# NSA compression with 64-row weight halves and value products head by head, in a two-block transformer kernel on one Trainium2 core

### Which function is being tuned?

```python
def compress(t, w, pe):
    blocks = t[:, win_idx] + pe                       # B, 15, 32, 64
    return blocks.reshape(B, n_cmp, NSA_CMP_LEN * D) @ w   # (15 x 2048) @ (2048 x 64)

k_cmp = compress(kc, cmp_w[0], cmp_pe[0])
v_cmp = compress(vc, cmp_w[1], cmp_pe[1])
s_cmp = jnp.einsum('bthd,bcd->bhtc', q, k_cmp).astype(jnp.float32) * scale
p_cmp = masked_softmax(s_cmp, cmp_mask)
o_cmp = jnp.einsum('bhtc,bcd->bthd', p_cmp.astype(v_cmp.dtype), v_cmp)
...
o = (g[:, :, 0, :, None] * o_cmp + g[:, :, 1, :, None] * o_sel + g[:, :, 2, :, None] * o_win)
```

### Which lines change?

The compression weights are stored as 64 rows x 32 places instead of 128 rows x 16 pairs of places, and come as two chunks (keys, values) of 64 x 2048. The transposed input is made once, by four transposes, in partitions 0 to 63. The windows hold the raw values in 15 of 16 columns and the position term in the 16th (copies in place of additions). The product has the weights (64 x 64) as its stationary side and the windows (64 x 16) as the moving one, 32 products for the keys and then 32 for the values. VectorE adds the 16th column of the result to the other 15; two more transposes bring the results into the former form, which adds a turn to each engine's `compress` generator. In `t_values` all products of one head are issued before those of the next.

```diff
@@ t_compress
-        c = t.chunk("cmp", l)
-        wv = c.raw.rearrange("p (s m d) -> p s m d", s=2, m=16)
+        w2 = [t.chunk("cmp", l, s) for s in range(2)]
         b = t.take("B", "cmp in", l)
...
         for s, c0 in ((0, RQ + 256), (1, VV)):
             for q in range(2):
-                at = slice(256 * s + 128 * q, 256 * s + 128 * q + 128)
-                for h in range(2):
-                    m = t.mm(ps[64 * h:64 * h + 64, b, at], self.Z(q, c0, 64), self.C("ident"), True, True)
+                m = t.e.transpose(ps[0:64, b, 256 * s + 128 * q:256 * s + 128 * q + 128], self.Z(q, c0, 64),
+                                  self.C("ident"))
...
-        t.wait_ge(*t.at("landed", c.key))
-        for m_ in range(16):
-            for s in range(2):
-                m = t.mm(ps[32 * s:32 * s + 15, b, 0:64], V.G[:, s, m_, :], wv[:, s, m_, :], m_ == 0, m_ == 15)
+        for s in range(2):
+            wcv = w2[s].raw.rearrange("p (m d) -> p m d", m=32)
+            t.wait_ge(*t.at("landed", w2[s].key))
+            for m_ in range(32):
+                m = t.mm(ps[0:64, b, 16 * s:16 * s + 16], wcv[:, m_, :], V.G[:, s, m_, :], m_ == 0, m_ == 31)
+            m.then_inc(*t.up(f"full{b}" if s else "pe"))
+            t.mark("used", w2[s].key)
+        yield
+        b = t.take("B", "cmp kv", l)
+        t.wait_ge(*t.empty("cmp", l))
+        t.wait_ge(*t.free(b))
+        for s in range(2):
+            m = t.e.transpose(ps[0:15, b, 64 * s:64 * s + 64], V.kvc[:, s, 0:15], self.C("ident")[0:64, 0:64])
         m.then_inc(*t.up(f"full{b}"))
@@ v_compress
+        v.cp(V.kv_, pc[:, :, 15]).then_inc(*v.up("dve"))
+        v.wait_ge(*v.last)
+        for s in range(2):
+            m = v.ts(V.kvc[:, s, 0:15], pc[:, s, 0:15], V.kv_[:, s:s + 1], None, ALU.add)
+        m.then_inc(*v.up(f"free{b}"))
+        yield
@@ g_compress
-            for h in range(2):
-                at = slice(64 * h, 64 * h + 64)
-                for hh in range(2):
-                    src = V.kcT[at, 256 * s + 16 * hh:256 * s + 16 * hh + 240]
-                    pe = self.K("pe", 32 * l + 16 * s + 8 * hh, 8)[at, :]
-                    m = g.tt(V.G[at, s, 8 * hh:8 * hh + 8, :], src.rearrange("p (w m h) -> p h m w", m=8, h=2)[:, h],
-                             pe.unsqueeze(2).broadcast_to([64, 8, 15]), ALU.add)
+            src = V.kcT[:, 256 * s:256 * s + 256]
+            g.cp(V.G[:, s, :, 15], self.K("pe", 64 * l + 32 * s, 32)[0:64, :])
+            for hh in range(2):
+                m = g.cp(V.G[:, s, 16 * hh:16 * hh + 16, 0:15],
+                         src[:, 16 * hh:16 * hh + 240].rearrange("p (w m) -> p m w", m=16))
@@ t_values
-        for c0, pair in ((0, (0, 1)), (256, (2, 3))):
-            ops = [paths(h) for h in pair]
-            for i in range(len(ops[0])):
-                for e in range(2):
-                    l_, r_, q0 = ops[e][i]
-                    m = t.mm(self.ps[64 * e:64 * e + 64, b, c0 + q0:c0 + 256], l_, r_, i == 0, i == len(ops[0]) - 1)
+        for h in range(4):
+            lo, c0, ops = 64 * (h % 2), 256 * (h // 2), paths(h)
+            for i, (l_, r_, q0) in enumerate(ops):
+                m = t.mm(self.ps[lo:lo + 64, b, c0 + q0:c0 + 256], l_, r_, i == 0, i == len(ops) - 1)
@@ layout
-    d["wcmp"] = np.ascontiguousarray(a["nsa_cmp_w_2"].reshape(2, 2, 16, 2, 64, 64).transpose(0, 3, 4, 1, 2, 5)
-                                     ).reshape(2, P, 2048)
+    d["wcmp"] = np.ascontiguousarray(a["nsa_cmp_w_2"].reshape(2, 2, 32, 64, 64).transpose(0, 3, 1, 2, 4)
+                                     ).reshape(2, 64, 4096)
```

More of the change, by code:

```diff
@@ L28 @@
            cc=(168, 8), ps=(176, 4), cw=(180, 12), sgw=(192, 512), plw=(704, 512),
-           rw=(1216, 320), gq=(1536, 4), gkv=(1540, 2), pe=(1542, 64))
-NCOL = 1606
+           rw=(1216, 320), gq=(1536, 4), gkv=(1540, 2), pe=(1542, 128))
+NCOL = 1670
 ROW = dict(qkg=(0, 640), sgg=(640, 512), sgb=(1152, 512), rb=(1664, 40), fb=(1704, 8),
@@ L290, in source @@
     if name == "cmp":
-        return t_in["wcmp"][at[0]], "raw"
+        return part(t_in["wcmp"][at[0]], at[1]), "raw"
     if name == "mla":
@@ L1955, in views2 @@
         V.cT = self.s2[:, 0:768].rearrange("p (i n) -> p i n", i=3)
-        V.kct, V.vct, V.kr = V.cmpb[:, 40:56], V.cmpb[0:15, 64:128], V.cmpb[0:15, 128:256]
+        V.kvc = V.cmpb[0:64, 0:32].rearrange("p (s c) -> p s c", s=2)
+        V.kv_, V.kct, V.vct, V.kr = V.cmpb[0:64, 32:34], V.cmpb[:, 40:56], V.cmpb[0:15, 64:128], V.cmpb[0:15, 128:256]
         V.pcp = V.cmpb[:, 256:376].rearrange("p (t h c) -> p t h c", t=2, h=4)
         V.pcT = V.cmb[0:15, :].rearrange("p (h n) -> p h n", h=4)
-        V.kcT = V.mzb[:, 1024:1536]
-        V.G = V.pbs[1][:, 0:480].rearrange("p (s m c) -> p s m c", s=2, m=16)
+        V.kcT = V.mzb[0:64, 1024:1536]
+        V.G = V.pbs[1][0:64, 0:1024].rearrange("p (s m c) -> p s m c", s=2, m=32)
         V.sgl = self.lf[:, 24:48].rearrange("p (t n) -> p t n", t=2)
@@ L2330, in t_compress @@
         t.wait_ge(*t.free(b))
-        t.wait_ge(*t.at("landed", c.key))
-        for m_ in range(16):
-            for s in range(2):
-                m = t.mm(ps[32 * s:32 * s + 15, b, 0:64], V.G[:, s, m_, :], wv[:, s, m_, :], m_ == 0, m_ == 15)
+        for s in range(2):
[11 more added lines that the diff above has]
+            m = t.e.transpose(ps[0:15, b, 64 * s:64 * s + 64], V.kvc[:, s, 0:15], self.C("ident")[0:64, 0:64])
         m.then_inc(*t.up(f"full{b}"))
-        t.mark("used", c.key)
         yield
         b = t.take("B", "cmp k", l)
-        t.wait_ge(*t.empty("cmp", l))
+        t.wait_ge(*t.empty("cmp kv", l))
         t.wait_ge(*t.free(b))
@@ L2367, in a_compress @@
         a.wait_ge(*a.full("cmp in", l))
-        a.ac(V.kcT, ps[:, b, :]).then_inc(*a.up(f"free{b}"))
+        a.ac(V.kcT, ps[0:64, b, :]).then_inc(*a.up(f"free{b}"))
+        yield
         yield
@@ L2393, in v_compress @@
         b = v.bank("cmp", l)
+        pc = ps[0:64, b, 0:32].rearrange("p (s c) -> p s c", s=2)
         v.wait_ge(*v.at("used", ("z", l, 5, 1)))
         v.wait_ge(*v.full("cmp", l))
+        v.cp(V.kv_, pc[:, :, 15]).then_inc(*v.up("dve"))
[3 more added lines that the diff above has]
+        m.then_inc(*v.up(f"free{b}"))
+        yield
+        b = v.bank("cmp kv", l)
+        v.wait_ge(*v.full("cmp kv", l))
         v.cp(V.kr[:, 0:64], ps[0:15, b, 0:64])
         v.cp(V.kr[:, 64:128], ps[0:15, b, 0:64])
-        v.cp(V.vct, ps[32:47, b, 0:64]).then_inc(*v.up(f"free{b}"))
+        v.cp(V.vct, ps[0:15, b, 64:128]).then_inc(*v.up(f"free{b}"))
         v.wait_ge(*v.at("path exp", l))
@@ L3259, in layout @@
     put("gkv", cols(a["mla_kv_norm_g_2"]))
-    put("pe", a["nsa_cmp_pe_2"].reshape(2, 2, 16, 2, 64).transpose(3, 4, 0, 1, 2).reshape(P, 64))
+    put("pe", a["nsa_cmp_pe_2"].transpose(3, 0, 1, 2).reshape(64, 128))
     d["colp"] = colp
```

### Where does the old version spend its time?

The page is one execution under the profiler, slowest core; times in us unless marked ns, Lnnn a source line. Parts: engine busy times, 40 slices in busy tenths (PEclk is TensorE's granted clock), DMA queues, the critical chain, the costliest instruction groups (busy, mean ns, idle before and its releaser), DMA issues.

```text
span 1776.5 us, 24285 instructions
## 1 busy us (share of the span) xinstructions
PE 1626.5 (92%) x10110; PEld 1376.7 (77%) x10110; DVE 806.1 (45%) x1502; ACT 727.3 (41%) x1044; POOL 518.8 (29%) x186
## 2 busy tenths in 40 slices
PE   5999889998898999979999778999899998779997
PEld 4756767787896777868888667999788886679996
DVE  2723678634666785253342453222343523632221
ACT  3324377533336674342223333444422233344442
POOL 1200035431000453333000045655431000456553
PEclk8989989999998999989999988999999999989999
DMA  9577379865624798424334133555444332335550
GB/s 387 203 258 271 125 269 347 306 251 206 225 96 190 287 350 309 161 72 153 132 110 166 57 137 115 190 190 181 133 159 144 130 143 72 119 119 202 190 189 25
DMA packets 46621, 327.28 MB, mean 184 GB/s; under 512 B 5424, under 2 KB 5424, under 8 KB 8752
## 3 DMA queue, kind: packets, MB, share of 16 engines
q1 hardware_dynamic: 46512, 325.73, 51.0%
HBM read 324.66 MB, written 1.05 MB: 183 GB/s over the span
## 4 chain that ended last, share of the span: by engine, by line
PE 77%; DVE 15%; ACT 4%; DMA 2%; POOL 1%; issue 1%; DVEq 0%; SPq 0%; ACTq 0%; POOLq 0%
PE ps L201 26%; PE ps L204 16%; PE ps L206 16%; PE ps L205 16%; DVE lo L212 5%; DMA raw<-in_wmod 2%; ACT hi L209 1%; PE ps L2486 1%; DVE xn L212 1%; DVE ar L212 1%; POOL lo L212 1%; DVE hTl L212 1%; DVE gl L212 1%; DVE big L220 1%; DVE st L220 1%
## 5 line engine op out<-in xcount | busy, mean ns | idle before, releaser
L212 POOL TENSOR_TENSOR lo<-raw,hi 128x2048 fp32r<-128x2048 f32 (+2 forms) x92 | 425.8, 4639 | 662.1 <-ACT hi L209 662.1
L209 ACT ACTIVATE hi<-raw 128x2048 fp32r<-128x2048 f32 (+2 forms) x216 | 396.0, 1863 | 33.4 <-PE ps L206 19.0
L212 DVE TENSOR_TENSOR lo<-raw,hi 128x2048 fp32r<-128x2048 f32 (+1 forms) x124 | 337.6, 2740 | 118.4 <-ACT hi L209 118.3
L201 PE MATMUL ps<-hT,raw 128*128 128x256 f32 x1024 | 231.4, 382 | 0.0
L201 PEld LDWEIGHTS ps<-hT,raw 128*128 128x128 f32 x1024 | 191.0, 190 | 29.5 <-issue 4.0
L204 PE MATMUL ps<-hTh,hi 128*128 128x256 f32 x640 | 184.7, 289 | 9.9 <-POOL hTl L212 5.1
L205 PE MATMUL ps<-hTl,hi 128*128 128x256 f32 x640 | 183.6, 287 | 0.0
L206 PE MATMUL ps<-hTh,lo 128*128 128x256 f32 x640 | 183.5, 287 | 0.0
L204 PE MATMUL ps<-hi,gh 128*128 128x512 f32 x320 | 132.0, 412 | 13.3 <-DVE lo L212 13.2
L204 PEld LDWEIGHTS ps<-hTh,hi 128*128 128x128 f32 x640 | 125.5, 196 | 11.7 <-POOL hTl L212 5.9
L204 PE MATMUL ps<-hi,hTh 128*128 128x512 f32 (+3 forms) x320 | 119.8, 374 | 15.4 <-DVE hTl L212 10.5
(11 more groups left out here) (280 smaller groups left out, 2674.7 us busy)
## 6 DMA issues: line engine op xcount, KB each, us to landing
raw<-in_wgu SPq DMA_DIRECT2D x64, 1024.0 KB, 4.8
raw<-in_wmod SPq DMA_DIRECT2D x48, 1024.0 KB, 5.4
raw<-in_wdn SPq DMA_DIRECT2D x32, 1024.0 KB, 4.8
raw<-in_wgt SPq DMA_DIRECT2D x32, 1024.0 KB, 4.9
raw<-in_wup SPq DMA_DIRECT2D x32, 1024.0 KB, 4.8
raw<-in_wdown SPq DMA_DIRECT2D x32, 1024.0 KB, 5.1
raw<-in_wz SPq DMA_DIRECT2D x12, 1024.0 KB, 5.0
raw<-in_wbr SPq DMA_DIRECT2D x8, 1024.0 KB, 5.8
```

Of the source, the lines that this page charges most:

```text
L201: return self.e.matmul(o, l, r, start=first, stop=last)
L209: return self.e.activation(o, a, f, **kw)
L212: return self.e.tensor_tensor(o, a, b, op)
```

### How long did it take before?

| what | value |
|---|---|
| median of 3 runs | 1779.73 us (1778.27 to 1781.2) |
| the profiled execution's own time | 1778.27 us |
| its span | 1776.5 us |
| mean granted TensorE clock | 0.956 |
| TensorE busy / VectorE / ScalarE / GpSimd | 92% / 45% / 41% / 29% |
| mixers' stage of the second block | 842 to 1045 us and 1338 to 1541 us |

### What was predicted before the run?

TensorE, busy 92% of the span, was taken as the bound. Terms of +9.85 us a layer without the clock and +5 for it made +14.85, +29.7 in two layers on 1778.27: 1808 us, range 1792 to 1818.

### Faster or slower?

The kernel now needs 1.8% more time.

The changed kernel takes 1808.18 us (median of four runs, 1801.62 to 1813.25) beside 1779.00 us (1771.84 to 1781.2) of the kernel before on the same chip. The ratio is 1.0175, with a 95% interval of 1.0147 to 1.0203: 26 to 36 us slower. The forecast was 1808 us, the range 1792 to 1818. Over all 29 executions on record the changed kernel has a median of 1811.11 us (1801.36 to 1817.32), and two further sets of the kernel before, of 24 and 17 executions, have medians of 1781.3 and 1779.57 us. The profiled execution, 1817.32 us, is the longest of the 29, so its total says less than its pieces.

What follows compares the result with a forecast made beforehand.

Steps and rivals of the forecast that it cites:

- the likeliest case: The granted clock falls inside the new compression's products, giving 1808 us (own range 1802 to 1814); chance 0.52.
- Part 1: Transposed input of the compression: 8 products removed, 4 transposes added; -0.5 us a layer (bounds -0.6 and 0).
- Part 2: Compression product: 128 passes at 57 ns, 7.3 us; +5.4 us a layer (bounds 0 and +12.4).
- Rivals 3: In the compression, a 64-column load costs nearly what a 128-column one does: +14 us, 1822; chance 0.05.
- 5: Cheap compression: passes at about 30 ns and a clock that holds, +1.9 instead of +5.4, total 1791; chance 0.08.
- Part 6: Granted clock falls inside the new compression, slowing its products and the gates behind: +5 us a layer (bounds 0 and +6.8).
- Part 3: Extra turn in the compress part: two transposes and a switch back, +0.3 us (0.2 to 0.5); other engines' work hidden.
- Part 4: Value products head by head: three-path branch 8.1 us instead of 4.06, +4.05 a layer; other three branches lose nothing.
- rival 2: Value products stay in program order: six groups lose 1.2 us each, less one covered per layer, +4.8: 1813; chance 0.10.
- Part 5: One filler step moves from behind value products and MLA scores to the compress part: +0.6 us a layer (0 to +3.6).
- Rival 4: Not slower: TensorE's 12.6 us of idle a layer absorbs the 9.85 added, 1778 to 1780 us; chance 0.03.

### Why was the prediction right, point by point?

The median is the forecast, and the likeliest case (clock falls, 0.52) is what happened. One step, the clock, had its size only by luck within wide bounds, and one reason given for it did not hold. The measured pieces below add up to +14.6 us in the first layer and +16.2 in the second, where the marks give +14.2 and +15.9 and the forecast was +14.85 for each.

- **Part 1, transposed input.** Forecast -0.5; 1.03 us became 861.58 - 861.15 = 0.43, so -0.6. The caution about the transpose mode with column tiling (the Trainium skill, TensorEngine Tiling (Array Packing), Restrictions and Gotchas) cost nothing here: transposes with 64 output columns at column 0 run at 0.11 us each.
- **Part 2, compression.** Forecast 57 ns a pass, from two rows of load durations; measured 58 to 59 at full clock, and 60 with the row's entry in the version with half the places (64 in 3.84 us). So 7.5 to 7.7 us of product time at full clock against 7.3 forecast, +5.8 against +5.4. The reason given, that all products stand in one corner and nothing runs beside anything, is what the version with two column halves bears out (3.84 us instead of 7.7). Rivals 3 (112 ns) and 5 (30 ns) are out, the second with a lesson: 30 ns is real, but only with two column groups. The 57 ns came from a difference between means of load records that are themselves longer than the passes (192 and 137 ns), so how close it came is more than the method could promise.
- **Part 6, clock.** Forecast +5 a layer, bounds 0 and 6.8. Measured 10.47 + 5.50 - 7.7 - 3.65 = +4.6 in the first layer and 11.40 + 6.16 - 7.7 - 3.65 = +6.2 in the second; the low stretches are 10.2 and 13.7 us where I had taken 6.8 as the first case and 13.6 as the upper one. Mean 5.4, inside the bounds. The size of this term came out of a range, not out of an understanding: the earlier trace rows showed a 6.8 us stretch behind 3.6 us of thin products, and the forecast had nothing that says how long a fall lasts behind 7 us of them. The windows-stationary row, just as busy for 3.68 us, had no fall, so "a stretch with no idle inside" is not the condition; and the version with 2 wide products in between showed that an unbroken row of thin products is not needed either.
- **Part 3, extra transposes.** 890.75 - 890.54 = 0.21 us of the forecast 0.3. GpSimd's copies took 862.43 to 864.92, 2.5 us, and were done 4.9 us before TensorE came to the product; the gate chunks were not late.
- **Part 4, values.** Forecast 8.1 us for four heads, measured 8.06 in both layers, and +8.5 us in the runs with that edit alone. The reading behind it, that the 15-row path of the next head does not pass the 128-row products of this one, fits the 2.02 us per head, but was not tested alone: these heads are also five products deep and not two, and no run tells the change of rows from the depth. The two-product branches kept 1.57 us; rival 2 is out (the prediction's text calls it the third). The Trainium skill, TensorE: Matmul & The Clock Gate, Part 2, has products stay in program order. The trace does not agree: 8 products head by head take the time of 8 in pairs, and the passes of the row at 1047.97 start in twos, the first at 1047.974 and 1047.988, 14 ns apart, where the passes within one head of the NSA branch start 0.1 us or more apart; so products of the other column half do pass here.
- **Part 5, filler.** Forecast 2.9 us earlier for 3.5 us of work taken out, +0.6; measured 16.19 - 13.30 = 2.89, and idle of 2.03 and 1.11 us instead of 1.06 and 1.55. The prediction had looked for the second of these waits at about its former length; it is 0.44 us shorter and the first 0.97 us longer.
- **Rival 4, the idle absorbs it.** Over the stage, now 217.0 and 217.2 us long, TensorE is busy 204.54 and 205.24, so idle 12.5 and 12.0 us as against 12.6 and 12.4. Nothing was absorbed: the waits' releasers stand behind TensorE's own products, and they moved with them.

```profile
851.00:1068.00 217.00, 204.54 (x1134) 170.51 (x1135) 82.87 (x313) 63.18 (x177) 18.46 (x21) 0.96 0.32 111
1361.40:1578.60 217.20, 205.24 (x1135) 171.22 (x1135) 82.41 (x309) 61.78 (x176) 18.70 (x22) 0.96 0.30 105
```

The clock elsewhere moved too, in both directions: the MLA values of the first layer take 2.88 us at low clock now and 1.56 before, in the second layer 1.76 now and 2.83 before. These falls shift from execution to execution with what stands ahead of them, and the sum neither had them nor needed them.

### What carries over to other kernels?

Small f32 products that all stand in one column group were paced by the load of their stationary side, here 58 ns a pass for 64 columns and 112 ns for 128. Two streams in different column groups, in turn, ran at nearly twice the rate, 29 ns a pass with 15 stationary columns and 30 with 64. So the first thing to look for is a second column group for the second stream: with the operands as changed it brought back 19.6 of 31.1 us. Making the side with fewer columns stationary (15, not 64) hardly changed the products then (3.68 us against 3.84); what it spared was the fall of the clock. With all products in one column group it was not run.

In the value products, an order in which products with the same number of rows stand together and neighbours write to different column groups is worth keeping (4.06 against 8.06 us). In the branches whose products all have 128 rows, two to a head, the order made next to no difference (1.57 us against 1.52 and 1.56). When TensorE is the bound, filler in front of a wait doesn't hide added products if the wait's releaser stands behind those same products.

### What did the runs show of the hardware that I had not expected?

- The granted clock fell with TensorE busy without a gap, when it did products with small moves (16 columns) behind larger loads (64 columns): 2.6 to 4.0 us after the first of them in the unmixed rows of the changed kernel and of three experiments (values in pairs, two column halves, half the places), at both layers. It fell also where half of the time went to wide products (9.7 and 13.8 us in), and it did not fall in the 33.8 us of the version with eight wide products behind every eight thin ones. With the windows stationary, 3.68 us with 15-column loads and 64-column moves, it did not fall, though the same number of passes ran. Whether the small move or the larger load matters was not separated.
- A low stretch behind the same row of products was 10.2 or 13.7 us long after 7.7 us' worth of them, and 3.4 or 6.8 us after half as much. What sets its length stays open: the two layers of one execution need not agree.
- Ahead of the changed code the executions differ by up to 13.6 us (839.1 to 852.7 us at one mark), with low stretches of the clock at other places. A single profiled span can't show a change of 10 us in this kernel. Stages measured from mark to mark do better, but low stretches inside them still shift by some microseconds: from the first layer's transposes to the end the version with values in pairs is 27.1 us above the kernel before, and the changed kernel 30.1, where 8.1 us should lie between them.
